# When three broadcast weight vectors are loaded in a two-layer FFN and mixer kernel

**Profile.** How to read it: one execution, slowest core, us unless ns; L and a number is a source line. 1 busy time by engine, 2 the same in 40 slices (tenths; PEclk the granted TensorE clock), 3 DMA queues, 4 the chain that set the end, 5 groups by cost and what they waited for, 6 DMA issues and landing times.

```text
span 1778.8 us, 22264 instructions
## 1 busy us (share of the span) xinstructions
PE 1763.0 (99%) x8359; PEld 1473.8 (83%) x8359; DVE 1188.7 (67%) x1580; ACT 907.6 (51%) x1382; POOL 92.8 (5%) x209
## 2 busy tenths in 40 slices
PE   8999999999999999999999999999999999999998
PEld 7888888888888888888888888887888888888887
DVE  8867766876755666566686766566666667676664
ACT  6655444666444544445464544454444546454443
POOL 4001000200000010001000100001000100010000
PEclk9999999999999999999999999999999999999999
DMA  8337776643777687766586577758776667557773
GB/s 264 120 118 218 225 224 207 179 132 99 239 228 225 204 254 226 225 213 209 196 258 208 166 236 229 230 182 256 231 230 214 204 201 256 194 170 248 222 220 109
DMA packets 312859, 367.68 MB, mean 207 GB/s; under 512 B 76368, under 2 KB 245872, under 8 KB 312496
## 3 DMA queue, kind: packets, MB, share of 16 engines
q1 hardware_dynamic: 310272, 358.51, 63.8%
q0 software_dynamic: 2176, 7.75, 1.5%
q10 hardware_dynamic: 304, 0.01, 0.0%
HBM read 345.23 MB, written 20.97 MB: 206 GB/s over the span
## 4 chain that ended last, share of the span: by engine, by line
PE 92%; DMA 4%; DVE 3%; issue 0%; SPq 0%; ACT 0%; DVEq 0%; POOLq 0%; POOL 0%; ACTq 0%
PE Dp L1921 17%; PE Dp L1923 17%; PE Dp L1922 17%; PE Tp L1922 6%; PE Tp L1923 6%; PE Tp L1921 6%; PE Gp L1921 6%; PE Gp L1922 6%; PE Gp L1923 6%; DMA Z<-held 2%; DVE wlo L1227 1%; DMA held_piece<-inner 1%; PE Gp L2108 1%; PE Tp L2099 1%; PE Dp L2132 1%; PE Tp L1936 0%
## 5 line engine op out<-in xcount | busy, mean ns | idle before, releaser
L1227 DVE TENSOR_TENSOR wlo<-raw,whi 128x1024 fp32r<-128x1024 f32 (+1 forms) x608 | 711.7, 1208 | 332.5 <-ACT whi L762 331.7
L762 ACT ACTIVATE whi<-raw 128x1024 fp32r<-128x1024 f32 (+1 forms) x608 | 607.6, 1045 | 461.2 <-PE Dp L1923 269.6
L1921 PE MATMUL Dp<-whi,a_hi 128*128 128x512 f32 (+2 forms) x768 | 292.5, 381 | 3.4 <-DVE a_lo L1292 3.0
L1923 PE MATMUL Dp<-whi,a_lo 128*128 128x512 f32 (+2 forms) x768 | 287.5, 374 | 0.0
L1922 PE MATMUL Dp<-wlo,a_hi 128*128 128x512 f32 (+2 forms) x768 | 287.2, 374 | 0.0
L1921 PE MATMUL Dp<-whi,b_hi 128*128 128x512 f32 (+1 forms) x492 | 194.5, 395 | 0.3 <-DVE wlo L1227 0.3
L1923 PE MATMUL Dp<-whi,b_lo 128*128 128x512 f32 (+1 forms) x492 | 191.5, 389 | 0.0
L1922 PE MATMUL Dp<-wlo,b_hi 128*128 128x512 f32 (+1 forms) x492 | 191.3, 389 | 0.0
L1921 PE MATMUL Gp<-whi,a_hi 128*128 128x512 f32 x480 | 186.9, 389 | 2.7 <-DVE wlo L1227 2.7
L1921 PE MATMUL Tp<-whi,a_hi 128*128 128x512 f32 x480 | 186.8, 389 | 0.0
L1923 PE MATMUL Gp<-whi,a_lo 128*128 128x512 f32 x480 | 186.8, 389 | 0.0
(11 more groups left out here) (266 smaller groups left out, 2056.1 us busy)
## 6 DMA issues: line engine op xcount, KB each, us to landing
raw<-in_ffn_w_gate_up SPq DMA_DIRECT2D x176, 512.0 KB, 4.9
raw<-in_w_in SPq DMA_DIRECT2D x132, 512.0 KB, 4.6
raw<-in_ffn_w_down SPq DMA_DIRECT2D x88, 512.0 KB, 4.6
raw<-in_w_gate SPq DMA_DIRECT2D x44, 512.0 KB, 3.8
raw<-in_w_up SPq DMA_DIRECT2D x44, 512.0 KB, 4.9
raw<-in_w_down SPq DMA_DIRECT2D x44, 512.0 KB, 4.5
held<-Z SPq DMA_DIRECT2D x120, 128.0 KB, 2.7
Z<-held SPq DMA_DIRECT2D x120, 128.0 KB, 4.7
```

The source lines that it names most:

```text
L762: return nc.scalar.activation(whi[g % W][0:rows, c0:c0 + n], raw[g % R][0:rows, c0:c0 + n], ACT.Copy).then_inc(hi_done, 1)
L1227: return V.tensor_tensor(wlo[g % W][0:rows, c0:c0 + n], raw[g % R][0:rows, c0:c0 + n], whi[g % W][0:rows, c0:c0 + n].bitcast(F32), ALU.sub ...
L1921: mm(o, hi, wh, start=start, stop=False, skip_group_check=True)
L1923: return mm(o, lo, wh, start=False, stop=stop, skip_group_check=True)
```

**Starting point.**

| what | value |
|---|---|
| median of 3 runs | 1782.61 us (1778.89 to 1785.88) |
| the profiled execution's own time | 1780.5 us |
| its span in the profile | 1778.8 us |
| PE (TensorE) busy | 1763.0 us, 99% |
| DVE (VectorE) busy | 1188.7 us, 67% |
| ACT (ScalarE) busy | 907.6 us, 51% |
| POOL (GpSimd) busy | 92.8 us, 5% |
| granted TensorE clock | 0.999 |
| traffic with HBM | 206 GB/s over the span |

**Reference program.**

```python
def rms_norm(x, g):
    xf = x.astype(jnp.float32)
    y = xf * lax.rsqrt(jnp.mean(xf * xf, axis=-1, keepdims=True) + EPS)
    return (y * g.astype(jnp.float32)).astype(x.dtype)

def swiglu(h, w_gate_up, w_down):
    gu = h @ w_gate_up
    g, u = jnp.split(gu, 2, axis=-1)
    return (jax.nn.silu(g) * u) @ w_down

def second_block(x, ...):
    for l in range(DEPTH):                      # DEPTH = 2
        h = swiglu(rms_norm(x, ffn1_pre[l]), ffn1_w_gate_up[l], ffn1_w_down[l])
        x = x + 0.5 * rms_norm(h, ffn1_post[l])
        h = hybrid_mixer(rms_norm(x, mix_pre[l]), w_in[l], ...)
        x = x + rms_norm(h, mix_post[l])
        h = swiglu(rms_norm(x, ffn2_pre[l]), ffn2_w_gate_up[l], ffn2_w_down[l])
        x = x + 0.5 * rms_norm(h, ffn2_post[l])
    return x
```

**Modification.** GpSimd issues each of the three broadcast loads only after tile 0's product of a given step of this FFN: step 4, 6 and 8 of 0 to 10 (counts 5, 7 and 9 of `fm[0]`). Before, it issued them one behind the other after the reciprocal root of the norm ahead of the FFN. The loop runs for both layers of the second block, so six transfers of 512 KB are moved.

```diff
                 for t in range(2):
                     x_rstd(t, s)
                 for j, n in enumerate(("ffn1_post_2", "mix_post_2", "ffn2_post_2")):
+
+                    pool.wait_ge(fm[0], NJ * f_21(l) + 2 * j + 5)
                     pool.dma_start(gp[j][:, :], A[n][l].partition_broadcast(P)).then_inc(gains_in[1], 16)
                 for t in range(2):
                     y_rstd(t, s)
```

**Predicted.** TensorE was taken to bound the kernel; at most 3.0 us of its waits would go and nearly nothing be added, so 1782.6 - 2.6 = 1780.0 us, range 1776 to 1785 us.

**After the run.** About level: a run takes 0.21% less time than it did.

The kernel with the change takes 1777.36 us (median of 22 runs, 1775.99 to 1781.69), the kernel before 1781.27 us (22 runs, 1778.89 to 1785.88): 3.9 us less by the medians, ratio 0.9979 with a 95% interval of 0.9973 to 0.9985, that is 2.7 to 4.8 us. The profiled execution took 1777.61 us, its span is 1775.9 us, against 1778.8 us before: 2.9 us less.

The account below looks back on a forecast made before the run.

Parts of the forecast that it names:

- The bound: Whole kernel: TensorE, busy for 99% of the span, bounds it; only its idle time behind the gain transfers can be won.
- The size: TensorE's waits at the start of the FFNs: at most 3.0 us go away, 1782.6 - 2.6 = 1780.0 us, 0.15% less.
- The slack of one fetch, 8.3 us: First fetch of a turned block in the FFN: about 8.3 us long before TensorE waits, estimated as 10.62 - 2.3.
- A lone transfer hides: Later FFN steps: one 512 KB transfer lengthens a fetch by 2.0 us to 6.7 us, inside the slack; all six hide.
- The late use of the gains: End of the FFN: last transfer lands in 7.1 us, tens of microseconds before VectorE reads the gains; that wait should not bind.
- The way to the slower side: Steady part of the FFN: less slack, six transfers each cost 2.3 us, giving 1793.4 us; slower by over 0.5%, chance 0.03.

Follow-up runs that it names:

- two buffers: Against the kernel before: loads still bunched at the beginning, each tile's turned blocks stored in two HBM buffers by turns; 1778.85 us against 1779.87 us, ratio 0.9995.

**Why the prediction was right, and where it was not.**

**The main cause.** Three 512 KB broadcast loads issued within 1.2 us at the beginning of the FFN stretched the first round trip of tile 0's turned blocks through HBM (fetch, next store, next fetch). Counted from VectorE's product of step 0 to its work on the fetched block of step 1, it took 21.75 us in layer 0 and 23.78 us in layer 1, and TensorE can bridge 21.4 us. VectorE waited for the late block with the weights' remainder (`wlo`) behind it, and TensorE waited 0.3 and 2.3 us there, and 0.3 us in the next round of layer 0. With the loads spread over later steps the trips take 19.60 and 20.51 us, those waits are gone, and the span is 2.9 us shorter.

**The bound: right.** It was said that TensorE, busy for 99%, sets the time and that only its waits behind `wlo` can be won. They went from 3.0 us to 0.2 us.

**The size: within the range, but the gain was put too small.** A gain of 2.6 us was forecast from waits of 3.0 us. The medians moved by 3.9 us, with an interval of 2.7 to 4.8 us, and by 2.75 us when the change was measured again. The waits that went account for 2.8 us; what makes up the rest of the 3.9 us is not shown. The time was put at 1780.0 us and is 1777.36 us, 2.6 us lower: 1.3 us of that is the gain, and 1.3 us is the starting value, which was 1782.61 us as the median of 3 runs and is 1781.27 us over 22 runs.

**The slack of one fetch, 8.3 us: wrong.** This was the step of the working that failed, though the forecast of the time held. It took TensorE's wait to depend on the length of the fetch. With all three transfers at step 4 a fetch took 10.2 us and TensorE did not wait in that FFN. With all three after step 1 the first fetch of layer 0 took 4.78 us and TensorE waited 2.0 us, since the store behind it took 9.51 us. At the beginning of the FFN the slack belongs to the round trip of fetch, store and fetch, and is 21.4 us counted from the product of step 0. The number 8.3 us came out by subtraction because, in the kernel before, the first fetch was the only one of the three that was stretched much (in layer 1: 10.62 us, then a store of 3.02 us and a fetch of 5.26 us, against medians of 2.7 us and 4.7 us).

**A lone transfer hides: right, but its size was put too small.** A fetch met by one transfer was put at 6.7 us, inside the slack of 8.3 us. With one load left at the beginning the first fetch took 6.2 us and TensorE did not wait. In the kernel with the change a fetch beside the lone load at 749 us took 7.8 us, and in its second profile one at 1290 us took 8.3 us; with no loads at all nothing in those places took over 5.2 us. TensorE did not wait there either, but by the 8.3 us it would have been close. With no loads at all the kernel took 1776.97 us and with the change once more 1777.43 us; both have the ratio 0.9984 to the kernel before on their chip. These ratios are known to about 1.5 us, and a gain beyond that is not to be seen there.

**The late use of the gains: right.** The last load of layer 0 goes out at 749.07 us, takes at most 8.1 us to land, and is first read at 797.08 us.

**The way to the slower side: wrong in its reason.** It said that the steady part has less slack than the beginning, so that six lone loads would cost a wait of 2.3 us each. None of them cost a wait. The steady part has more slack: there TensorE bridged a 10.2 us fetch. A tile's products follow each other every 16.3 us there, against 7 us between the first two, which is the likely reason but was not tried alone. But a place among the first steps can make the kernel slower: all three loads together after step 1 gave 1782.36 us against 1780.18 us before, a ratio of 1.0013 (1.0004 to 1.0021).

**What to carry to other kernels.**

Ask of a prefetch which latency chain is under way when it starts, not only how full the DMA engines are. Here the pipeline that had just started, whose first two blocks follow each other more closely than the later ones, had the least room. Loads that are needed a hundred microseconds later could go where the pipeline is full, and moving them by one step only was slightly worse than leaving them. Where a wait looks like "one late transfer", follow the chain back to the last point that did not depend on it and compare that whole length between kernels.

**What the runs showed of the hardware.**

A bunch on GpSimd's queue stretches small transfers on SyncE's queue. A 128 KB fetch with a median of 4.7 to 4.9 us took 8.55 to 10.62 us with three 512 KB loads beside it, and 6.2 to 8.3 us with one. The windows of 10 us (us, busy us and instructions by engine, clock, DMA share, GB/s) at the start of the FFN in layer 1, kernel before:

```profile
1205.00:1215.00 10.00, 10.00 (x46) 8.29 (x45) 7.82 (x10) 4.42 (x7) 3.40 (x5) 1.00 0.84 272
1215.00:1225.00 10.00, 10.00 (x46) 8.29 (x45) 6.16 (x7) 4.69 (x6) 0.00 (x0) 1.00 0.81 263
1225.00:1235.00 10.00, 7.65 (x34) 6.04 (x33) 4.97 (x8) 5.24 (x8) 0.00 (x0) 1.00 0.78 254
```

TensorE's 2.35 us of idle time stand in the third window, 16 to 26 us behind the transfers at 1209 us. Of such windows over a bunch, 640 to 650 us in the kernel before reads 329 GB/s, and 1215 to 1225 us with all three after step 1 reads 339 GB/s. At such a rate the 1.57 MB of three loads take 4.6 to 4.8 us (an estimate: 1.57 / 0.339 and 1.57 / 0.329). The two fetches were longer than their median of 4.7 us by 3.9 and 5.9 us. The Trainium skill, page "DMA: Bandwidth & Descriptors", section "Issuing engines are not separate DMA queues", says that transfers started by the scalar, sync or gpsimd engine run on the same 16 DMA engines and interleave. These traces agree: the loads stood on another engine's queue, and the fetch beside them took about double its median.

One thing stays open. In the mixer of layer 1, near 1490 us, TensorE has a short wait for `wlo` behind stores of another kind (`held_piece`), of 1.9 us with no transfers, 1.0, 0.7 and 0.4 us in the runs with all three at step 4, with one first and with two buffers, 0.2 and 0 us in the two profiles of the change, and none in the kernel before and in that with all three after step 1. Each figure is from a single profile of its kernel. Whether the time that the FFN frees is in part given back there, or the wait comes and goes by itself, was not tried.
